# Differential attention: where the two softmax maps are weighed and scaled

**Trace summary.** One profiled execution on the slowest core, in us unless ns is written; L12 is line 12 of the kernel. 1 busy time (PEld: TensorE's weight loads), 2 busy tenths in 40 slices (PEclk: granted clock), 3 DMA queues, 4 the chain that ended last, 5 costly groups with the idle time before them and its releaser, 6 DMA issues.

```text
span 2562.2 us, 32133 instructions
## 1 busy us (share of the span) xinstructions
PE 2485.8 (97%) x11898; PEld 1986.2 (78%) x11898; DVE 1357.0 (53%) x2122; ACT 1054.1 (41%) x1443; POOL 1137.3 (44%) x586
## 2 busy tenths in 40 slices
PE   7989999999899999999999999999999999999998
PEld 4658888888676788888876877888888757888887
DVE  6975644644445566366346664652544464652453
ACT  5564322235566642223334253532334443532333
POOL 5844445444343444444443423444444313444443
PEclk9999999999999999999999999999999999999999
DMA  5215546524222265464343312324323121324322
GB/s 147 67 58 159 186 145 191 181 88 117 82 58 75 58 181 181 139 197 161 96 121 107 99 50 73 84 77 112 99 73 100 62 66 51 84 80 119 92 83 67
DMA packets 398713, 273.50 MB, mean 107 GB/s; under 512 B 10195, under 2 KB 381907, under 8 KB 398588
## 3 DMA queue, kind: packets, MB, share of 16 engines
q1 hardware_dynamic: 384764, 221.52, 30.2%
q10 hardware_dynamic: 13824, 50.34, 5.3%
HBM read 269.70 MB, written 2.12 MB: 106 GB/s over the span
## 4 chain that ended last, share of the span: by engine, by line
PE 81%; ACT 6%; DVE 5%; POOL 5%; issue 2%; SPq 0%; DMA 0%; DVEq 0%; ACTq 0%; POOLq 0%
PE ps L716 25%; PE ps L718 24%; PE ps L717 24%; POOL act L2441 2%; POOL weight_lo L2398 2%; ACT weight_hi L2542 1%; DVE act L1998 1%; PE ps L1420 1%; PE ps L1062 1%; PE ps L1036 1%; PE ps L1024 1%; ACT arena L2880 1%; PE ps L1021 1%; DVE tmp L1826 1%; DVE u_lo L1592 0%
## 5 line engine op out<-in xcount | busy, mean ns | idle before, releaser
L2398 POOL TENSOR_TENSOR weight_lo<-weight_raw,weight_hi 128x1024 fp32r<-128x1024 f32 (+4 forms) x418 | 947.7, 2288 | 1247.9 <-ACT weight_hi L2542 1245.9
L718 PE MATMUL ps<-u_hi,weight_lo 128*128 128x512 f32 (+1 forms) x2456 | 931.3, 379 | 0.0
L716 PE MATMUL ps<-u_hi,weight_hi 128*128 128x512 f32 (+1 forms) x2248 | 881.4, 392 | 18.2 <-DVE u_lo L1524 8.0
L717 PE MATMUL ps<-u_lo,weight_hi 128*128 128x512 f32 (+1 forms) x2248 | 870.5, 387 | 0.0
L2542 ACT ACTIVATE weight_hi<-weight_raw 128x2048 fp32r<-128x2048 f32 (+2 forms) x215 | 366.9, 1707 | 576.5 <-PE ps L718 540.8
L718 PEld LDWEIGHTS ps<-u_hi,weight_lo 128*128 128x128 f32 x2456 | 463.3, 189 | 87.5
L716 PEld LDWEIGHTS ps<-u_hi,weight_hi 128*128 128x128 f32 x2248 | 424.0, 189 | 124.6 <-issue 20.6
L717 PEld LDWEIGHTS ps<-u_lo,weight_hi 128*128 128x128 f32 x2248 | 424.1, 189 | 87.8 <-issue 3.3
L718 PE MATMUL ps<-act_hi,weight_lo 128*128 128x512 f32 (+1 forms) x748 | 281.6, 376 | 0.0
L716 PE MATMUL ps<-act_hi,weight_hi 128*128 128x512 f32 (+1 forms) x704 | 270.1, 384 | 2.6 <-DVE act_lo L1493 2.6
L717 PE MATMUL ps<-act_lo,weight_hi 128*128 128x512 f32 (+1 forms) x704 | 269.3, 382 | 0.0
(11 more groups left out here) (345 smaller groups left out, 2795.4 us busy)
## 6 DMA issues: line engine op xcount, KB each, us to landing
weight_raw<-in_ffn_w_up SPq DMA_DIRECT2D x132, 512.0 KB, 5.2
arena<-in_ada_w ACTq DMA_DIRECT2D x96, 512.0 KB, 5.8
weight_raw<-in_ffn_w_down SPq DMA_DIRECT2D x64, 704.0 KB, 4.6
weight_raw<-in_ffn_w_gate SPq DMA_DIRECT2D x44, 512.0 KB, 4.0
weight_raw<-in_ev_w_in SPq DMA_DIRECT2D x10, 1024.0 KB, 5.3
weight_raw<-in_conv_w_pw SPq DMA_DIRECT2D x16, 512.0 KB, 5.6
weight_raw<-in_ple_w_gate SPq DMA_DIRECT2D x16, 512.0 KB, 3.8
weight_raw<-in_attn_w_qkv SPq DMA_DIRECT2D x16, 512.0 KB, 5.2
```

The source lines that it names most:

```text
L716: pe.matmul(bank, w[0], x[0], start=start, stop=False)
L717: pe.matmul(bank, w[0], x[1], start=False, stop=False)
L718: return pe.matmul(bank, w[1], x[0], start=False, stop=stop)
L2398: low_part = pool.tensor_tensor(w_lo[r][:, cols], raw[r][:, cols], w_hi(k0 + j)[:, cols].bitcast(F32), ALU.subtract)
```

**Old kernel.**

| what | before |
|---|---|
| median of 3 runs | 2559.6 us (2558.55 to 2559.84) |
| the profiled execution | 2563.97 us |
| its span in the trace | 2562.2 us |
| TensorE matmul busy | 2485.8 us (97%) |
| VectorE busy | 1357.0 us (53%) |
| ScalarE busy | 1054.1 us (41%) |
| GpSimd busy | 1137.3 us (44%) |

**Computes.**

```python
logits = jnp.einsum('bhcqd,bhckd->bhcqk', q_blk, k).astype(jnp.float32)
logits = logits + bias[None, :, None]
logits = jnp.where(dist >= 0, logits, -jnp.inf)
probs = jax.nn.softmax(logits, axis=-1)
w = probs[:, :, 0] - lam * probs[:, :, 1]          # two maps per head
return jnp.einsum('bhqk,bhkd->bhqd', w.astype(v.dtype), v)
...
o = rms_norm(o, sub_g) * (1.0 - lambda_init)
return o.reshape(B, S, N_HEADS * V_DIM) @ w_o
```

**Modification.** GpSimd's `normalise` and the semaphore `scaled` go. VectorE folds the first row sum into the weight of the second map (lambda times sum 1 over sum 2), adds the weighed second map to the first, and then scales the result by the reciprocal of the first row sum with four instructions of its own. For heads 0 to 6 this moves ahead of the copy of the output and of the q and k gains; for head 7 it stays behind them. GpSimd waits for `mixed` of the head before it goes on to the low halves of the next weight slot.

```diff
--- before.py
+++ after.py
@@ -496,7 +496,6 @@
         max_done = sem("max_done")
         exp_done = sem("exp_done")
         inv_done = sem("inv_done")
-        scaled = sem("scaled")
         mixed = sem("mixed")
         turned = sem("turned")
         turned_dve, turned_act = sem("turned_dve"), sem("turned_act")
@@ -1087,7 +1086,7 @@
                 G = HEADS
                 first = stages["qk0"][2]
                 x0 = n.take(x_ready, DC)
-                l0, s0, q0 = n.take(ln_done, G), n.take(scaled, 4 * G), n.take(squared, G)
+                l0, q0 = n.take(ln_done, G), n.take(squared, G)
                 m0, c0 = n.take(mixed, 4 * G), n.take(o_copied, G)
                 n.take(exp_done, 8 * G)
 
@@ -1903,7 +1902,7 @@
                 n.take(squared, G)
                 n.take(exp_done, 8 * G)
                 n.take(o_done, G)
-                r0, s0 = n.take(rinv_done, G), n.take(scaled, 4 * G)
+                r0 = n.take(rinv_done, G)
                 vv = v_sb[:].rearrange("p (b n) -> p b n", b=NB)
 
                 def values_out(s):
@@ -1938,10 +1937,9 @@
 
                     dve.wait_ge(exp_done, 8 * (g + 1))
                     if g > 0:
-                        dve.wait_ge(scaled, s0 + 4 * g)
                         dve.wait_ge(mixed, 4 * g)
                     link(dve.reciprocal(rowinv[:, 4:8], rowsum[:, 4:8]))
-                    link(dve.tensor_scalar(rowinv[:, 4:8], rowinv[:, 4:8], lam[:, 6:7], None, ALU.mult))
+                    link(dve.scalar_tensor_tensor(rowinv[:, 4:8], rowinv[:, 4:8], lam[:, 6:7], rowsum[:, 0:4], ALU.mult, ALU.mult))
                     dve.reciprocal(rowinv[:, 0:4], rowsum[:, 0:4]).then_inc(inv_done, 1)
 
                 def mix(g):
@@ -1951,9 +1949,13 @@
                         if g == G - 1:
                             for k in ((0, 1), (2,), (3,), (4,))[b]:
                                 low_u(k, i0 + k + 1, chunk(act, k))
-                        dve.wait_ge(scaled, s0 + 4 * g + b + 1)
-                        dve.scalar_tensor_tensor(probs("diff", g, 0, b), probs("diff", g, 1, b), rowinv[:, 4 + b:5 + b],
-                                                 probs("diff", g, 0, b), ALU.mult, ALU.add).then_inc(mixed, 1)
+                        if b == 0:
+                            dve.wait_ge(inv_done, g + 1)
+                        m = probs("diff", g, 0, b)
+                        link(dve.scalar_tensor_tensor(m, probs("diff", g, 1, b), rowinv[:, 4 + b:5 + b], m, ALU.mult, ALU.add), 0 if b == NB - 1 else 1)
+                    for b in range(NB):
+                        m = probs("diff", g, 0, b)
+                        dve.tensor_scalar(m, m, rowinv[:, b:b + 1], None, ALU.mult).then_inc(mixed, 1)
 
                 def finish(g):
                     dve.wait_ge(rinv_done, r0 + g + 1)
@@ -1987,6 +1989,8 @@
                     if 0 <= i - 1 < G:
                         logits(i - 1, (2, 3))
                         reciprocals(i - 1)
+                        if i - 1 < G - 1:
+                            mix(i - 1)
                     if i == G + 1:
                         finish(G - 3)
                     if 0 <= i - 2 < G:
@@ -1997,8 +2001,8 @@
                             dve.wait_ge(qk_root, 2 * i + t + 1)
                             dve.scalar_tensor_tensor(q_chunk(8 * t + i), q_chunk(8 * t + i), pcol(gain), rinv[t],
                                                      ALU.mult, ALU.mult).then_inc(qk_normed, 1)
-                    if 0 <= i - 1 < G:
-                        mix(i - 1)
+                    if i == G:
+                        mix(G - 1)
                     if 0 <= i - 3 < G and i - 3 != G - 3:
                         finish(i - 3)
 
@@ -2423,12 +2427,6 @@
                     pool.tensor_scalar(chunk(h, c), chunk(h, c), pcol(f"{name}_g", at + c), pcol(f"{name}_b", at + c),
                                        ALU.mult, ALU.add).then_inc(h_new, 1)
 
-            def normalise(g):
-                pool.wait_ge(inv_done, g + 1)
-                for b in range(NB):
-                    m = probs("diff", g, 0, b)
-                    pool.tensor_scalar(m, m, rowinv[:, b:b + 1], None, ALU.mult).then_inc(scaled, 1)
-
             def side_sums(c):
 
                 acc = side_acc[c % 2]
@@ -2477,7 +2475,7 @@
                         if len(units) == 2:
                             low_halves(nexts[0], 0, 1)
                         if i >= 1:
-                            normalise(i - 1)
+                            pool.wait_ge(mixed, 4 * i)
                         if nexts[-1] == "wo":
                             if i == HEADS:
                                 pool.wait_ge(mixed, 4 * HEADS)
```

**After the run.** Run time stayed within half a per cent, down by 0.22%.

| what | before | after |
|---|---|---|
| median of 10 runs, taken together | 2559.96 us (2558.55 to 2560.82) | 2555.14 us (2551.22 to 2557.0) |
| ratio, 95% interval | | 0.9978 (0.997 to 0.9986) |
| span of the profiled execution | 2562.2 us | 2552.6 us |
| TensorE's idle time before the value products, 650 to 900 us | 4.5 us | 0.5 us |

A forecast was written before the change was run, and what follows sets the result against it. TensorE was taken to bound the stage, with 8.3 us of idle time to win; nearly all of 4.5 us plus about 1.5 us, together 6 us, less 0.5 us for head 7, gave 2554.1 us, range 2549.5 to 2559.5 us.

The forecast's parts named there:

- The place of the wait: Before the value products TensorE idles 4.5 us until VectorE drains the next head's q tile; nearly all of it goes.
- How much earlier the drain comes: VectorE's drain of the next q tile comes 1.2 to 1.9 us earlier, with ScalarE's square up to 0.6 us late.
- GpSimd's part: GpSimd loses 4.27 us of scaling but waits for the mix; low halves begin within 1 us of before, gaining nothing.
- Scores and transposes: Of TensorE's 3.8 us of idle time before the scores and the transposes, about 1.5 us goes.
- The last head: Head 7's mix, still behind the copy, gets four more instructions, up to 1.85 us, before the transposes; 0.5 us lost.
- The sum: About 6 us of TensorE's idle time saved, less 0.5 us for head 7, leaves 5.5 us: 2554.1 us.
- The way to a slower end: Late copy delays ScalarE's square and root chain beyond the mix's gain, about 1 us a head: 2567 us; slower, chance 0.07.

**Why the prediction was right.**

**Main cause.** The kernel became faster mainly because VectorE now drains TensorE's next q tile before TensorE needs its bank: the mix no longer stands between the q and k gains and that drain. TensorE's idle time before the value products fell from 4.5 to 0.5 us. With the mix moved alone, and GpSimd scaling as before, the kernel took 2553.3 us against 2560.3 us, ratio 0.9973 (0.9962 to 0.9985), which the runs do not tell from the whole change (0.9978, 0.997 to 0.9986). In the traces, the clock's falls taken off, the attention became 4.7 us shorter by it, and 6.3 us by the whole change. With VectorE scaling but the mix left in its old place the kernel took 2559.2 us, 0.9993 (0.9984 to 1.0002), and the attention in its trace became 2.9 us shorter: GpSimd's freed time is the smaller part.

**The place of the wait.** Forecast: the drain of the next q tile sets 4.5 us of idle time, and nearly all of it goes. Measured: 4.0 us of it went. Right, but with luck. Of the 4.5 us, 3.13 us stood before the first value product alone. A drain that comes 1.2 to 1.9 us earlier, as the forecast had it, would have left 1.2 to 1.9 us of that: with the mix moved alone the drain came 1.2 us earlier in that head, and 1.9 us of the wait stayed. In the whole change it came 2.6 us earlier, for the reasons that follow, and 0.5 us stayed.

**How much earlier the drain comes.** Forecast: 1.2 to 1.9 us. Measured, in a steady head: 2.8 us (10.11 us behind the last reciprocal against 12.92 us). This step was mis-sized, for two reasons. The copy was taken to end up to 0.6 us too late for ScalarE's square, because the scaling was priced at the mix's 1.85 us; it took 1.28 us, and the copy ended 0.1 us before ScalarE was ready. And the gains were taken at 2.94 us for the two, as before; they took 1.98 us.

**GpSimd's part.** Forecast: that its low halves begin within 1 us of before buys nothing. The 1 us was right: they began 3.54 us behind the last reciprocal instead of 4.50 us. That it buys nothing was the step that failed. They slow VectorE's gains while both run; begun 0.96 us earlier they also ended earlier, and the gains took 0.96 us less. In the steady heads that did nothing for the time, as the drain was early enough already: with the mix moved alone the drain came 1.4 us later than in the whole change, and two heads took the same 53.07 us. In the first head it did: the wait was 1.9 us with the mix moved alone and 0.5 us in the whole change, and that is most of the 1.6 us between their traces in the attention.

**Scores and transposes.** Forecast: 1.5 us of the 3.8 us that TensorE idled there goes. Measured: 1.7 us (1.8 and 2.0 us became 1.0 and 1.1 us). Right.

**The last head.** Forecast: 0.5 us lost, by four more instructions in front of its transposes. Measured: nothing was lost, so this term was too large by 0.5 us. From the step with the last scores on, the attention took 35.60 us before and 35.57 us after. GpSimd's next low half, let go by the end of this mix, began at 851.87 us, and TensorE came to the transposes at 853.15 us: the mix had 1.3 us in hand.

**The clock.** Not in the forecast: in the profiled execution before, TensorE's clock fell to 1.2 GHz behind the 3.13 us wait (granted 0.87 and 0.79 in two stretches of 5 us), which cost 1.5 us more; behind the 0.5 us of the kernel after it did not, nor behind the first waits of 1.9 and 1.8 us in the kernels with the mix moved alone and with the old place kept.

**The sum.** Forecast 5.5 us, 2554.1 us; measured 4.8 us, 2555.14 us. In idle time of TensorE the sum was 6 us and 5.7 us went. That the medians show somewhat less is within their interval (3.6 to 7.7 us by the ratio), and the runs of either kernel spread by 2 to 6 us with the granted clock. That the forecast sum fits so well is in part luck. By its own drain, 1.2 to 1.9 us earlier, the first head would have kept a wait of over 1 us that the sum let go, while the last head was charged 0.5 us that it did not cost; and the drain then came earlier than forecast.

**The way to a slower end.** Named was: VectorE's late copy of the output that pushes ScalarE's root chain by more than the mix gives back, 2567 us. It did not happen, but it was the right danger. With GpSimd's wait for the mix taken out, much of it did: mix and scaling took 7.4 us, ScalarE stood idle 4.11 us for the copy, and the kernel took 2561.2 us.

**What to carry to other kernels.**

Look at what stands in an engine's program order in front of the instruction that frees another engine's buffer, and move what nobody waits for yet into a stretch where the engine idles; here that alone gave 4.7 of the 6.3 us that the attention gained in the traces. Once the wait has changed sides, more speed on that engine gives nothing: a drain 1.4 us earlier still changed the steady heads by nothing. Before work is moved into an idle stretch of VectorE, see what GpSimd does beside it, and if an in-order copy for a third engine stands behind the moved work, either keep GpSimd out of that stretch or put the copy first. Of the three kernels with the mix moved, the two that did one of these became faster (2555.1 and 2553.3 us) and the one that did neither did not (2561.2 us).

**What the runs showed of the hardware.**

VectorE's work on operands in SBUF pays heavily for GpSimd beside it. Two gains over 512 columns took 1.41 us with GpSimd idle, 1.98 and 2.94 us in part beside its subtractions, and 4.05 us in the first head. Four mixes took 1.94 us alone and 4.10 us beside it, and four scalings, which read a single tensor, 1.28 and 3.29 us; GpSimd itself only went from 4.76 to 5.19 us for its two subtractions. When the mix moved alone, the one over 512 columns started 0.07 us behind a subtraction (755.82 and 755.75 us) and took 2.87 us. The Trainium skill, page "SBUF — State Buffer", section "SBUF: two separate sides", states that VectorE and GpSimd share a pair of ports as a lock, which the one that starts first holds for its whole instruction, and that it concerns VectorE instructions in a mode that uses both ports or, against a GpSimd instruction that reads SBUF, with two SBUF inputs. The trace of that mix agrees roughly: of the 2.87 us about 2.1 us are beyond what such an instruction takes alone (0.74 us over 512 columns, the last step of a head's output, L1962), close to what was left of one subtraction (2.4 us, 4.76 us for two).

Where the clock falls to 1.2 GHz differs from trace to trace. The kernel before shows it once in the attention, at 683.6 us; the kernel without GpSimd's wait shows it in a later head, granted 0.54 from 825 to 830 us and 0.78 from 830 to 835 us, behind waits of only 1.0 and 0.4 us, while waits of 1.9 and 1.8 us in two other kernels were followed by none. Far behind the attention, where the kernels do not differ, the whole change was granted 0.83 from 2100 to 2120 us, the kernel before 0.83 from 2120 to 2140 us, and the kernel with the mix moved alone 1.00 in both. So its cost can't be read from one wait's length, and a single trace can stand 4 us off the median with nothing changed (2563.97 us before, against 2559.96 us).
